# First block of a two-layer network on one core: the scan, index, top-k and sparse-attention work runs beside the weight tiles

## What was changed

The first block gets one main list of 27 weight tiles (`z`, `qi`, `ki`, `gs`, `q`, `uk`, `uv`, `ps`, `ga`) and one list of side steps beside it on each engine, which holds the scan, the low-rank keys, the norm and turn of the scan's result, the index, the top-k and the attention. `xbc` now comes ahead of `z`, and the chain for `dt` runs beside `xbc`. The index scores, made for all 16 heads before one sum, are made for four heads at a time, with a running sum. VectorE takes two side steps for each tile, one ahead of its weight split and one behind it. In the softmax routine the values of a step come one turn later than its transposes, and ScalarE takes its exponentials one step later. The sparse attention spans the tiles of `ps` and `ga`; the engines no longer meet after it. Buffers are laid out anew. The diff, cut to its core:

```diff
@@ sequence
-    s += seq_tm("misc", 8, 288, 288) + seq_tm("z", 8, D, 512) + seq_fm("xbc", 8, 2048, 256)
-    s += seq_fm("qi", 8, D, 256) + seq_fm("ki", 8, 128, 128)
-    s += seq_tm("gs", 8, D, 512) + seq_tm("ps", 8, D, D)
+    s += seq_tm("misc", 8, 288, 288) + seq_fm("xbc", 8, 2048, 256) + seq_tm("z", 8, D, 512)
+    s += seq_fm("qi", 8, D, 256) + seq_fm("ki", 8, 128, 128) + seq_tm("gs", 8, D, 512)
     s += seq_fm("q", 8, D, 256) + seq_fm("uk", 2, D, D) + seq_tm("uv", 2, D, D)
-    s += seq_tm("ga", 8, D, 512) + seq_tm("pa", 8, D, D) + seq_tm("mva", 8, 512, 512) + seq_tm("wo", 8, D, D)
+    s += seq_tm("ps", 8, D, 512) + seq_tm("ga", 8, D, 512) + seq_tm("pa", 8, D, D)
+    s += seq_tm("mva", 8, 512, 512) + seq_tm("wo", 8, D, D)
@@ pe_soft: turn(i) makes the transposes, values(i) the products with the values
-            for i in range(len(steps)):
-                ...
+            for i in range(ns + 1):
+                if i:
+                    values(i - 1)
+                if i < ns:
+                    turn(i)
+                if i + 2 < ns:
+                    scores(i + 2)
                 yield
@@ ev_soft
+            if L.kind == "A":
+                act_scores(0)
+                yield
+                for i in range(ns + 1):
+                    if i < ns:
+                        turn(i)
+                    if i + 1 < ns:
+                        act_scores(i + 1)
+                    yield
+                return
...
@@ pe_before: the cumulative sums of dt, beside xbc (dve_before now begins with dve_dt)
-            yield
+            for _ in range(3):
+                yield
             b = W.take(T_, ("cum",), ("ev", ("cum",)), ("de",))
             T_.wait_ge("dt", "av")
...
@@ dve_scan: the product with cb moves behind a yield, beside the next half step
+                yield
+                if i < 8:
+                    V.wait_ge("dec", "exp", i)
+                    V.wait_ge("cb", i)
+                    V.e.tensor_tensor(e_[:, :, :], e_[:, :, :], ps["cb", i][:, 0:P].unsqueeze(1).to_broadcast([P, 4, P]),
+                                      ALU.mult).then_inc(*V.up("ev", ("cb", i)))
...
@@ index, four heads (c) at a time
+        def dve_index(V, tt, c):
+            n = P * (tt + 1)
+            V.own()
+            for q, hs in enumerate(ix_pairs(c)):
+                b = ps["ix", tt, c, q]
+                V.wait_ge("ix", tt, c, q)
+                for j, h in enumerate(hs):
+                    V.e.tensor_scalar(LG[:, h % 4, 0:n], b[:, j * T:j * T + n], 0.0, wi[:, tt, h:h + 1], ALU.max,
+                                      ALU.mult).then_inc(*V.up())
+                V.also("ev", ("ix", tt, c, q))
+            s = sc[:, tt, 0:n]
+            o = s if c == 0 else tmp2[0][:, 0:n]
+            V.own()
+            V.e.tensor_reduce(o, LG[:, :, 0:n].rearrange("p h k -> p k h"), AX.X, ALU.add).then_inc(*V.up())
+            V.own()
+            if c:
+                V.e.tensor_tensor(s, s, o, ALU.add).then_inc(*V.up())
+            else:
+                V.wait_ge("kd")
+                V.e.tensor_tensor(s, s, kd[:, 2, tt, 0:n], ALU.add).then_inc(*V.up())
@@ the main list (TensorE's; the others evict in the same order)
+                yield from pe_tm(L, "z", XP, 8, D, 512, x0)
+                yield from pe_fm(L, "qi", XP, 8, D, 256, x0)
+                yield from pe_fm(L, "ki", XP, 8, 128, 128, x0)
+                yield from pe_tm(L, "gs", XP, 8, D, 512, x0)
+                yield from pe_fm(L, "q", XP, 8, D, 256, x0)
+                yield from pe_fm(L, "uk", (CH, CL), 2, D, D, [("ckv", "lo", 1)])
+                yield from pe_tm(L, "uv", (CH, CL), 2, D, D, [("ckv", "lo", 1)])
+                yield from pe_tm(L, "ps", (SSH, SSL), 8, D, 512, [turned("ssdt", 8)])
+                yield from pe_tm(L, "ga", XP, 8, D, 512, x0)
@@ TensorE's side steps
+        def pe_side1(T_):
+            yield from pe_scan(T_)
+            pe_ckv(T_)
+            yield
+            yield
+            yield
+            yield
+            pe_turn(T_, "ssdt", part(Yt), 8, [("ssd", "y")])
+            pe_index(T_, 0, 0)
+            yield
+            pe_index(T_, 0, 1)
+            pe_index(T_, 0, 2)
+            yield
+            pe_index(T_, 0, 3)
+            pe_index(T_, 1, 0)
+            yield
+            pe_index(T_, 1, 1)
+            yield
+            pe_index(T_, 1, 2)
+            yield
+            pe_index(T_, 1, 3)
+            yield from pe_dsa(T_)
@@ VectorE's side steps, from the index on
+            dve_turn(V, "ssdt", 8, SSH, SSL)
+            dve_index(V, 0, 0)
+            yield
+            yield
+            dve_index(V, 0, 1)
+            dve_index(V, 0, 2)
+            yield
+            yield
+            dve_index(V, 0, 3)
+            dve_index(V, 1, 0)
+            yield
+            yield
+            dve_index(V, 1, 1)
+            yield
+            dve_largest(V, 0, 0)
+            yield
+            dve_index(V, 1, 2)
+            yield
+            dve_largest(V, 0, 1)
+            yield
+            dve_index(V, 1, 3)
+            att = ev_dsa(V)
             next(att)
+            yield
+            dve_largest(V, 1, 0)
+            yield
+            for i in range(8):
+                next(att)
+                yield
+                if i == 0:
+                    dve_largest(V, 1, 1)
+                yield
+            yield from att
@@ tensor
-            run(pe_tm(T_, "z", XP, 8, D, 512, x0))
             side = pe_before(T_)
             weave(pe_fm(T_, "xbc", XP, 8, 2048, 256, x0), side)
             run(side)
-            side = pe_scan(T_)
-            weave(pe_fm(T_, "qi", XP, 8, D, 256, x0), side)
-            weave(pe_fm(T_, "ki", XP, 8, 128, 128, x0), side)
+            side = pe_side1(T_)
+            weave(tiles1(T_), side)
             run(side)
-            weave(pe_tm(T_, "gs", XP, 8, D, 512, x0),
-                  after(2, pe_turn, T_, "ssdt", part(Yt), 8, [("ssd", "y")]))
-            run(pe_tm(T_, "ps", (SSH, SSL), 8, D, D, [turned("ssdt", 8)]))
-            pe_index(T_)
-            run(pe_fm(T_, "q", XP, 8, D, 256, x0))
-            run(pe_fm(T_, "uk", (CH, CL), 2, D, D, [("ckv", "lo", 1)]))
-            pe_dsa(T_)
-            meet(T_, "dsa")
-            pe_turn(T_, "o1", part(O1), 8, [])
-            run(pe_tm(T_, "ga", XP, 8, D, 512, x0))
+            pe_turn(T_, "o1", part(O1), 8, [("ev", ("dsa", "y", 7, 0))])
@@ vector
+            V.splits_last = True
+            side = dve_side1(V)
+            weave(tiles1(V), side, lambda: refill(V, None, True), lambda: next(side, None))
+            V.splits_last = False
             run(side)
```

More of the change, by code:

```diff
@@ L465, in program @@
         rs = sb(top, "rs", [P, 64])
+        mneg, PT0 = sb(top.again(), "mneg", [P, 512], F32R), sb(top.again(), "PT", [P, 512])
         tmp2 = sbs(2, top, "tmp2", [P, T])
@@ L511, in program @@
         C = sb(last(16), "C", [P, 16, T])
+        QI, Q1 = C[:, 0:8, :], C[:, 8:16, :]
+        O1 = sb(last(16), "O", [P, 2, D])
+        AL = sb(last(8), "YL", [P, 8, T], F32R)
         Z = sb(last(24), "Z", [P, 2, D])
@@ L514, in program @@
         SSH, SSL = sb(last(24), "Y", [P, 8, T], F32R), sb(last(32), "Y", [P, 8, T], F32R)
-        MH, ML = sb(last(8), "M", [P, 8, T], F32R), sb(last(16), "M", [P, 8, T], F32R)
+        MH, ML = sb(last(24), "M", [P, 8, T], F32R), sb(last(32), "M", [P, 8, T], F32R)
         c = one_.again()
         c.end = END - 32 * 1024
+        K1 = sb(c.again(), "K", [P, 8, T])
+        AH = sb(c.again(), "YH", [P, 8, T], F32R)
         Yt = sb(c, "Yt", [P, 2, D])
+        mraw = sb(c.again(), "mraw", [P, 512])
+        SG1 = sb(c.again(), "SG", [P, 2, D])
+        GA = sb(c.again(), "GA", [P, 2, D])
+        xd = sb(c, "xd", [P, 2, D])
+        V1 = sb(c.again(), "VV", [P, 2, D])
+        xe = sb(c, "xe", [P, D])
+        Eb = sbs(2, c, "E", [P, 4, P])
+        R = sbs(3, c.again(), "R", [P, 2, T + 3])
+        c2 = c.again()
+        SS1 = sbs(2, c2, "SS", [P, 4, 256])
+        bt = sb(c2, "bt", [P, 2, T])
+        Bt = sb(c, "Bt", [P, 512])
+        pv_ = sb(c, "pv", [P, 4, 256])
+        wi = sb(c, "wi", [P, 2, 16])
+        nrow = sb(c, "nrow", [P, D])
         drow = sb(c, "drow", [P, 48])
-        mneg = sb(c, "mneg", [P, 512], F32R)
         one = sb(c, "one", [P, P], F32R)
@@ L530, in program @@
         de = sb(c, "de", [P, 16])
[L531 to L538, removed]
         kd = sb(c, "kd", [P, 3, 2, T])
-        wi = sb(c, "wi", [P, 2, 16])
-        K1 = sb(c, "K", [P, 8, T])
-        V1 = sb(c, "VV", [P, 2, D])
         CH = sb(c, "CH", [P, 2, T], F32R)
         CL = sb(c, "CL", [P, 2, T], F32R)
[L545 to L555, removed]
+        c2 = Room(nc, c.at - 8 * 1024, c.end)
+        mK = sb(c2, "mK", [P, 8, T])
+        MA = sb(c, "MA", [P, 2, T])
+        sc = sb(c, "sc", [P, 2, T])
+        m8 = sb(c, "m8", [P, 8])
+        mx1, sm1 = sbs(2, c, "mx", [P, 4]), sbs(3, c, "sm", [P, 4])
```

(283 more changed lines are left out.)

96 lines of the change are left out of this document (15 added, 81 removed).

## The program it belongs to

```python
h = x @ w_in
g_ssd, g_att, z, xbc, dt_raw, q, c_kv, q_idx, k_idx, w_idx = split_cols(h, IN_SPLITS)
# SSD: 16 heads of 64, 4 groups, state 128, two chunks of 128 tokens
xbc = silu(causal_dwconv(xbc, conv_w, conv_b))
dt  = softplus(dt_raw + dt_bias)
y   = ssd_chunked_scan(xs, dt, -exp(a_log), bmat, cmat) + d_skip * xs
y   = group_rms_norm(y * silu(z)) * norm_w
# DSA: index scores over 16 heads of 64, the 64 best keys of each query, then attention over them
c_kv  = rms_norm(c_kv, kv_norm_w)
score = einsum('bqhs,bqh->bqs', relu(einsum('bqhd,bsd->bqhs', q_idx, k_idx)), w_idx)
_, idx = top_k(where(causal, score, -inf), 64)
s = q_lat @ c_kv[idx] - slopes * dist
o = softmax(s) @ c_kv[idx]                       # then w_uv per head
merged = sigmoid(g_ssd) * (y_ssd @ w_proj_ssd) + sigmoid(g_att) * (y_att @ w_proj_att)
x = layer_norm(ALPHA * x + merged @ w_out)
x = layer_norm(ALPHA * x + memory_xattn(x, mem, ...))   # shares the softmax routine with DSA
```

## Baseline

| what | value |
| --- | --- |
| median of 3 runs | 2899.09 us (2897.73 to 2900.48) |
| the profiled execution: its time, its span | 2899.49 us, 2897.5 us |
| mean granted TensorE clock | 0.947 of full speed |
| PE busy | 2685.5 us, 93% |
| PEld busy | 2320.5 us, 80% |
| DVE busy | 1960.4 us, 68% |
| ACT busy | 1524.9 us, 53% |
| chain that ended last | PE 84%, DVE 11%, ACT 3% |

### Profiler output for the unedited kernel

One profiled execution on the slowest core, in us unless ns is written; L12 is line 12 of the kernel. 1 busy time (PEld: TensorE's weight loads), 2 busy tenths in 40 slices (PEclk: granted clock), 3 DMA queues, 4 the chain that ended last, 5 costly groups with the idle time before them and its releaser, 6 DMA issues.

```text
span 2897.5 us, 34404 instructions
## 1 busy us (share of the span) xinstructions
PE 2685.5 (93%) x14799; PEld 2320.5 (80%) x14799; DVE 1960.4 (68%) x1938; ACT 1524.9 (53%) x1596; POOL 16.1 (1%) x30
## 2 busy tenths in 40 slices
PE   8989888998899899899976999999999999987998
PEld 8978877887799877798865888888888888866876
DVE  4557568464545755545454988889898898966854
ACT  4436333333344344334353777777777777755753
POOL 0000000000000000000000000000000000000000
PEclk9999988799899899899977999999999999998999
DMA  6545232243455544466402999999999999974432
GB/s 251 184 156 191 94 136 88 104 174 115 155 182 187 178 160 146 161 173 234 164 22 100 383 342 343 359 346 358 347 359 342 342 360 347 358 281 157 146 117 87
DMA packets 88638, 632.25 MB, mean 218 GB/s; under 512 B 9792, under 2 KB 9808, under 8 KB 13472
## 3 DMA queue, kind: packets, MB, share of 16 engines
q1 hardware_dynamic: 84496, 610.24, 57.6%
q0 software_dynamic: 3984, 19.76, 2.5%
HBM read 625.77 MB, written 4.19 MB: 217 GB/s over the span
## 4 chain that ended last, share of the span: by engine, by line
PE 84%; DVE 11%; ACT 3%; issue 1%; DMA 0%; DVEq 0%; SPq 0%; ACTq 0%
PE pw L713 14%; PE pw L715 14%; PE pw L714 14%; PE py L713 11%; PE py L714 11%; PE py L715 11%; DVE lo L695 2%; ACT hi L692 1%; PE pw L884 1%; PE pw L2246 1%; PE py L1148 1%; DVE st L919 1%; DVE X L926 1%; PE pw L859 1%; DVE X L933 1%
## 5 line engine op out<-in xcount | busy, mean ns | idle before, releaser
L695 DVE TENSOR_TENSOR lo<-raw,hi 128x2048 fp32r<-128x2048 f32 x414 | 942.7, 2278 | 495.6 <-ACT hi L692 495.1
L692 ACT ACTIVATE hi<-raw 128x2048 fp32r<-128x2048 f32 x414 | 786.2, 1900 | 435.7 <-PE py L715 350.4
L713 PE MATMUL pw<-XH,hi 128*128 128x256 f32 x1688 | 485.5, 288 | 13.0 <-DVE lo L695 4.9
L714 PE MATMUL pw<-XL,hi 128*128 128x256 f32 x1688 | 483.3, 286 | 0.0
L715 PE MATMUL pw<-XH,lo 128*128 128x256 f32 x1688 | 482.9, 286 | 0.0
L695 DVE TENSOR_TENSOR lo<-raw,hix 128x2048 fp32r<-128x2048 f32 x168 | 385.0, 2292 | 53.4 <-ACT hix L692 49.8
L714 PE MATMUL pw<-lo,GH 128*128 128x512 f32 x896 | 354.2, 395 | 0.0
L713 PEld LDWEIGHTS pw<-XH,hi 128*128 128x128 f32 x1688 | 330.1, 196 | 17.8 <-DVE lo L695 6.1
L692 ACT ACTIVATE hix<-raw 128x2048 fp32r<-128x2048 f32 x168 | 321.6, 1916 | 39.2 <-PE py L715 37.6
L714 PEld LDWEIGHTS pw<-XL,hi 128*128 128x128 f32 x1688 | 330.2, 196 | 1.3
L715 PEld LDWEIGHTS pw<-XH,lo 128*128 128x128 f32 x1688 | 329.7, 195 | 0.0
(11 more groups left out here) (508 smaller groups left out, 3873.0 us busy)
## 6 DMA issues: line engine op xcount, KB each, us to landing
raw<-in_wts SPq DMA_DIRECT2D x577, 1024.0 KB, 4.8
GB<-in_rows POOLq DMA_DIRECT2D x8, 1024.0 KB, 5.0
scratch_bias<-dr POOLq DMA_DIRECT2D x1, 3072.0 KB, 36.0
BI<-scratch_bias POOLq DMA_DIRECT2D x1, 2048.0 KB, 15.0
raw<-in_wts SPq DMA_DIRECT2D x3, 512.0 KB, 3.3
raw<-in_wts SPq DMA_DIRECT2D x2, 576.0 KB, 3.4
X<-in_x SPq DMA_DIRECT2D x1, 1024.0 KB, 5.3
nrow<-in_rows POOLq DMA_DIRECT2D x2, 512.0 KB, 3.9
```

The costliest lines, as they stand in the source:

```text
L692: L.e.activation(hi, raw, ACT.Copy).then_inc(*L.up("hi", n))
L695: L.e.tensor_tensor(lo, raw, f32(hi), ALU.subtract).then_inc(*L.up("lo", n))
L713: T_.e.matmul(o, x[0], w[0], start=first, stop=False)
L714: T_.e.matmul(o, x[0], w[1], start=False, stop=False)
```

## A guess before measuring

TensorE was taken to set the end, though not full, with a ceiling of 78 us on the gain. 78 - 20 (VectorE) - 8 (`dt`) - 8 (last attention step) = 42 us, hence 2857 us, range 2836 to 2882 us.

## On the chip

Run time went down by 1.0%.

| kernel | median, us | range, us | ratio to the kernel before, 95% interval |
| --- | --- | --- | --- |
| before | 2899.07 | 2897.73 to 2900.48 (4 runs) | 1 |
| after | 2869.53 | 2867.80 to 2872.78 (4 runs) | 0.9899 [0.9882, 0.9916] |

The change made the kernel 29.5 us faster, 1.0%. The profiled execution of after took 2869.92 us; its span is 2867.8 us against 2897.5 us, and the mean granted clock rose from 0.947 to 0.955.

The account below looks back on a forecast made before the run.

Parts of the forecast that it names:

- The ceiling of 78 us: From 230 to 540 us: most the change could gain, 40 us of TensorE idle time and 38 us of low clock.
- The two waits that it named: TensorE waits of 11.5 us in the scan and 9.2 us in the attention, which should mostly vanish behind weight tiles.
- The loss to VectorE around the top-k: Around the last index chunks and top-k, VectorE becomes the limit: 20 us lost over four or five tiles.
- The exposed last step and turn: Behind `ga`, the last attention step and its turn stay exposed: about 8 us lost.
- the `dt` term: Beside `xbc`, TensorE waits in its fourth step for VectorE's `dt` chain, behind the convolution and a split: about 8 us.
- The strongest slower way: Shared order, four banks: TensorE waits 4.3 us in each of 27 side steps, 116 us, near 2937 us; slower: chance 0.06.

## Review

### Why the prediction was right in its direction and 12 us off in size

The main cause of the gain is that the sparse attention, which used to run alone, now has weight tiles between its steps. With the tiles of `ps` and `ga` put behind the attention again, and nothing else changed, the kernel took 2902.81 us, 33.3 us more than with the change and more than the whole net gain of 29.5 us; that includes the second half of the top-k, which then runs bare too. Before, TensorE spent 58.5 us (478 to 536.5 us) in attention steps and the turn of their result, at a clock of 0.56 with 1 GB/s of weights arriving. After, the small products run beside `ps` and `ga`, and the clock is 0.94 over the stage from `gs` to `ga`, which fell from 188.8 to 163.3 us. The two other stages nearly cancel: the `xbc` tiles became 18.9 us longer, the scan with its tiles 19.1 us shorter. The Trainium skill, Perfetto Trace Analysis, Optimization Strategy, says that interleaving regimes with different most-contended engines can pay; this case agrees that it can, with those 33.3 us. By busy time, though, TensorE led VectorE in the attention before as well (45.6 against 37.4 of 58.5 us); what the tiles between its steps changed is the clock and the weights that arrive meanwhile.

**The ceiling of 78 us** was worked out as 40 us of idle time plus 38 us of low clock from 230 to 540 us, and the forecast was that waits in scan and attention mostly vanish and that the clock holds near 1. The two waits that it named did vanish: 11.5 us of scan waits became 0.9 and 9.2 us of attention waits became 0.4. But TensorE's idle time as a whole hardly fell, from 40.2 to 37.8 us over the same 1757 matmuls from the first tile of `z` or `xbc` to the end of `ga`, since new waits came. The gain there, 25.7 us, is nearly all clock: the busy time of these matmuls fell by 23.3 us. The scan stage with `z`, `qi` and `ki` fell by 19.1 us and ran at full clock, 69.86 of 72.1 us busy. This part is read from the two traces; no run undid the scan alone, nor the index in groups of four heads.

What was still lost can be estimated as the ceiling was, by busy time times granted clock. Work at full speed is then 47.1 us of the 70.4 beside `xbc`, 69.9 of the 72.1 in the scan stage, and 136.0 of the 163.3 from `gs` to `ga`. So some 23, 2 and 27 us remain lost, where the forecast had 8, none and 28.

**The loss to VectorE around the top-k**, put at 20 us, came out about right: of the 27 us just estimated, 8.4 us are the last step and turn, which leaves some 19. Leaving the 16 top-k rounds out gave back 10.3 us of the time, 14.0 us up to the next norm, so the rounds are a part of that loss and not all of it. New waits of 8.2 and 5.5 us stand there, with the clock at 0.80 from 440 to 482 us.

**The exposed last step and turn**, put at 8 us, was right. From the end of the last attention transposes beside `ga` at 526.1 us to the first `pa` matmul at 534.5 us the trace shows 8.4 us.

**The step that failed is the size of the `dt` term**, "about 8 us". The mechanism was as told: TensorE asks for the cumulative sums in its fourth step, and VectorE ends `dt` in its own fourth step. But the wait alone is 12.0 us, and the `xbc` tiles took 70.4 us instead of 51.5. The estimate names one convolution and one split. VectorE in fact ran about two tiles behind: when TensorE ended its fourth `xbc` tile at 251.9 us, VectorE had just begun the third tile's convolution. The chain of waits of after (start, us, what) shows it working through the third and fourth tile:

```profile
251.91 0.50 DVE C L1344
...
254.35 2.21 DVE lo L689
257.91 0.41 DVE C L1344
...
260.79 2.21 DVE lo L689
263.90 1.00 PE pw L1364 x4
```

From 251.91 us on, the rest of the third tile's convolution and its split come first, then the third step of `dt` and the fourth tile's convolution and split, and only then the last operations of `dt` that L1364 needs. While TensorE stood still and just after, the granted clock fell (windows of after; the first four tiles, the idle wait, then the next two tiles):

```profile
228.70:251.90 23.20, 23.18 (x194) 22.98 (x192) 17.61 (x31) 17.57 (x26) 0.00 (x0) 1.00 0.62 225
251.90:263.90 12.00, 0.00 (x0) 0.03 (x1) 11.29 (x23) 3.94 (x5) 0.00 (x0) 0.67 0.25 87
263.90:278.90 15.00, 14.99 (x104) 15.00 (x105) 4.04 (x7) 5.12 (x6) 0.00 (x0) 0.81 0.20 71
```

Two `xbc` tiles took 13.7 us there (265.2 to 278.9), against 11.6 us for two at full clock (half of the first four). With the `dt` chain run ahead of `xbc` and nothing else changed, the stretch fell by 14.1 us to 56.3 us and the kernel took 2856.45 us, 13.1 us less than the change as made. So the term of about 8 us was in fact 13 to 14 us. Another 8 or 9 us of the 23 stay lost even then (51.41 us busy at a clock of 0.94 in 56.3 us); the sum had no term for them, and the longest wait left there is 3.6 us for ScalarE's copy of `xs`. Beside `xbc` the sum thus left out some 15 us of loss, and 2 us in the scan. About 4 us gained outside this stretch, which it did not count either, offset a part: instead of the 42 us forecast, 29.5 were gained. That the kernel with the chain ahead lands within 1 us of the forecast is chance: about 8 us are lost beside `xbc` there, as forecast, but not to `dt`.

**One gain was not foreseen**: the softmax routine is shared with the memory attention, which became 2.8 us shorter. ScalarE's copy of a transposed block no longer stands behind a second block's exponentials, and TensorE's longest wait for it fell from 2.0 to 0.3 us. This is read from the traces only, where the same stage takes 24.1 to 25.8 us in all four kernels made from the changed one.

**The strongest slower way**, that the shared order and four banks make TensorE wait up to 4.3 us in each of 27 side steps, 116 us in all, did not come. Outside the `dt` step, the long waits were three: 8.2, 5.5 and 3.6 us. The banks can do it, though: when the cumulative sums were asked for two steps later, the `dt` wait fell to 0.5 us, but 8.4 us of wait for the bank that they held took its place, and the net was only 4.6 us. The same edit made VectorE read the sums one step later, so a part of the 8.4 us is that step.

### What to carry to other kernels

When small dependent steps run beside weight tiles, place each request a full tile behind the work that it needs, counted by where the answering engine really is: an engine that enters a stage two tiles late makes "the same step" two tiles late. Move short chains that others wait for ahead of the stage when the answering engine's own queue is full there (13.1 us here); when you ask later instead, look for the shared bank that the request holds meanwhile, since the wait can move there. Look at a stretch with low clock and no arriving weights first: putting the next tiles between its steps, and beside the second half of the top-k, was worth 33 us here. Add up idle time and clock apart, before and after: single waits that vanish say little if others come, and here the clock gave nearly all of the gain.

### What the runs showed of the hardware

From the first scaling pass of the next layer norm to the end of the span the changed kernel and the four made from it run the same program. In one trace of each it took 2272.5 us (changed, 595.3 to 2867.8), 2276.1 us (`dt` chain ahead), 2276.6 us (sums asked later), 2273.9 us (attention without tiles) and 2276.2 us (no top-k rounds). TensorE's waits there add up to 143.0 us in the changed kernel, 143.5 us with the `dt` chain ahead and 143.9 us without the rounds, while its busy time is 2124.27, 2127.50 and 2127.16 us, so the difference is mostly in TensorE's own pace and not in waits. What sets that pace was not looked into. Whole runs of one kernel spread as much (2867.80 to 2872.78 us for the changed kernel), so a difference of 3 to 5 us between two single traces should not be read as the effect of an edit.

ScalarE loaded activation tables more often after the change: 16 loads of 1283 ns from the start of `misc` to 560 us, against 11 before. The Trainium skill, ScalarE: Activation LUTs, What ACT_TABLE_LOAD costs, gives about 1283 ns for the load, and the trace agrees. It adds about 1380 ns of drain, about 2.66 us in all for every switch; here the measurement differs, since in after one ACTIVATE ends at 244.26 us, the load runs from 244.28 us and the next ACTIVATE starts at 245.58 us, 1.32 us in all. No long wait of TensorE in after ends on a load, and ScalarE is busy about half of that stretch (152.09 of 310 us).
